# One 128x128 matmul for the level products of two heads in a chunked scan

**Profile.** How to read it: one execution, slowest core, us unless ns; L and a number is a source line. 1 busy time by engine, 2 the same in 40 slices (tenths; PEclk the granted TensorE clock), 3 DMA queues, 4 the chain that set the end, 5 groups by cost and what they waited for, 6 DMA issues and landing times.

```text
span 4167.8 us, 67998 instructions
## 1 busy us (share of the span) xinstructions
PE 3026.0 (73%) x25020; PEld 1449.8 (35%) x25020; DVE 2744.5 (66%) x6901; ACT 1600.3 (38%) x4955; POOL 1518.4 (36%) x1307
## 2 busy tenths in 40 slices
PE   8998878877875555689875868887675576665555
PEld 5645775433321111134421524442241241232111
DVE  2756446776666676667877566787656786756764
ACT  3534232433332332345533344553432463322332
POOL 0000000444344444434534444454444444434443
PEclk9999999999997877799977979998897897888787
DMA  4165004999999999999999999999999999999998
GB/s 171 41 248 227 7 4 159 416 419 420 419 410 420 414 416 420 410 418 414 411 397 390 419 420 419 415 420 413 398 419 421 420 419 417 414 419 419 411 421 334
DMA packets 228426, 1507.71 MB, mean 362 GB/s; under 512 B 31086, under 2 KB 32073, under 8 KB 57601
## 3 DMA queue, kind: packets, MB, share of 16 engines
q0 software_dynamic: 185216, 1343.99, 78.2%
q1 hardware_dynamic: 42440, 159.26, 9.8%
q10 hardware_dynamic: 442, 0.12, 0.0%
HBM read 1500.17 MB, written 3.10 MB: 361 GB/s over the span
## 4 chain that ended last, share of the span: by engine, by line
DMA 46%; PE 19%; DVE 8%; ACT 5%; issue 3%; POOL 3%; SPq 0%; POOLq 0%; PEldq 0%; ACTq 0%; DVEq 0%
DMA t_ring<-in_peer_uv,t_eidx 44%; PE t_ps L2463 9%; DVE t_ring L1791 5%; POOL t_ring L1653 3%; PE t_ps L2341 2%; PE t_ps L2360 2%; ACT t_dg L1982 1%; DMA t_wq<-in_cv_w_pw 1%; ACT t_wgt L1976 1%; PE t_ps L2389 1%; PE t_ps L2419 1%; ACT t_wgt L1971 1%; PE t_ps L2205 1%; PE t_ps L2464 1%; ACT L1971 0%
## 5 line engine op out<-in xcount | busy, mean ns | idle before, releaser
L1653 POOL DMA_INDIRECT t_ring<-in_peer_uv,t_eidx x1280 | 1505.7, 1176 | 2266.7 <-PE t_ps L2466 1751.9
L2463 PE MATMUL t_ps<-t_ring,t_dg 64*64 64x512 f32 x2560 | 1548.8, 736 | 1000.6 <-ACT t_dg L1982 968.0
L1791 DVE SCALAR_TENSOR_TENSOR t_ring<-t_ring,t_hring 128x1024 f32<-128x1024 f32 x1024 | 1255.7, 1226 | 769.4 <-DMA t_ring<-in_peer_uv,t_eidx 766.7
L2466 PE MATMUL t_ps<-t_ring,t_dg 64*64 64x512 f32 x2560 | 1565.5, 743 | 0.0
L2465 PE MATMUL t_ps<-t_ring,t_dg 64*64 64x512 f32 x2560 | 1565.3, 743 | 0.0
L2464 PE MATMUL t_ps<-t_ring,t_dg 64*64 64x512 f32 x2560 | 1565.1, 743 | 0.0
L2463 PEld LDWEIGHTS t_ps<-t_ring,t_dg 64*64 64x64 f32 x2560 | 342.6, 155 | 1988.7 <-issue 1960.5
L1971 ACT ACTIVATE t_wgt<-t_dots 128x2 f32<-128x2 f32 x640 | 130.2, 203 | 1917.3 <-DVE t_ring L1791 1916.4
L1982 ACT ACTIVATE t_dg<-t_eye,t_wgt 128x64 f32<-128x64 f32 x1280 | 376.6, 340 | 1.0 <-ACT t_wgt L1976 0.2
L2466 PEld LDWEIGHTS t_ps<-t_ring,t_dg 64*64 64x64 f32 x2560 | 343.8, 155 | 0.0
L2465 PEld LDWEIGHTS t_ps<-t_ring,t_dg 64*64 64x64 f32 x2560 | 343.6, 155 | 0.0
(11 more groups left out here) (382 smaller groups left out, 4471.1 us busy)
## 6 DMA issues: line engine op xcount, KB each, us to landing
ev_mod_place<-in_mod_w SPq DMA_DIRECT2D x40, 1024.0 KB, 9.4
t_wq<-in_peer_w_q SPq DMA_DIRECT2D x62, 512.0 KB, 8.0
t_ring<-in_peer_uv,t_eidx POOLq DMA_INDIRECT x1280, 13.9
t_wg<-in_cv_w_pw SPq DMA_DIRECT2D x32, 512.0 KB, 7.9
t_wq<-in_cv_w_pw SPq DMA_DIRECT2D x24, 512.0 KB, 8.1
fr_wring<-in_ab_w_in SPq DMA_DIRECT2D x21, 512.0 KB, 3.4
ev_mod_ring<-in_mod_w SPq DMA_DIRECT2D x8, 1024.0 KB, 18.2
t_wg<-in_peer_w_q SPq DMA_DIRECT2D x16, 512.0 KB, 8.0
```

The source lines that it names most:

```text
L1653: pool.indirect_dma_start(ring[:, place[n], :], None, table, bass.IndirectOffsetOnAxis(ap=eidx[:, s % 2, r:r + 1], axis=0)).then_inc(row_i ...
L1791: V.scalar_tensor_tensor(ring[:, place[n], 0:D], ring[:, place[n], 0:D], 1.0, h_of(j), ALU.mult, ALU.mult, accum_out=dots[:, j % 2, r:r + ...
L2463: nc.tensor.matmul(straight[low], diagonal[low], row[low, 0:512], **ends)
L2466: nc.tensor.matmul(crossed[low], diagonal[high], row[high, 512:D], **ends).then_inc(S["used"], 1)
```

**Starting point.**

| what | value |
|---|---|
| time, median of 3 runs | 4170.06 us (4169.2 to 4170.9) |
| span of the profiled execution | 4167.8 us |
| TensorE busy / VectorE / ScalarE, share of the span | 73% / 66% / 38% |
| scan | about 377 to 662 us |
| TensorE busy in 389 to 662 us | 220.78 of 273.00 us |
| instruction queue over the program | 202 packets, 3.31 MB |
| VectorE product with the mask, line 1268, 128x256 | 421 ns each |
| ScalarE copy of a level product, line 1215 | 100 times, 373 ns each |

**Computes.**

```python
def rwkv_scan(r, w, kh, ka, kt, v, s0, reverse):
    def step(s, inp):
        r_t, w_t, kh_t, ka_t, kt_t, v_t = inp
        s = (s * w_t[:, :, None, :]
             - jnp.einsum('bhvk,bhk->bhv', s, kh_t)[..., None] * ka_t[:, :, None, :]
             + v_t[..., None] * kt_t[:, :, None, :])
        return s, jnp.einsum('bhvk,bhk->bhv', s, r_t)
    ...
    s_fin, y = lax.scan(step, s0, xs, reverse=reverse)
```

**Modification.** The triangular matrix of the level products (`AA[..., 1]`) becomes a buffer `AB` in which each column group holds a 128x128 matrix: the two heads' 64x64 matrices stand in opposite corners, and zeros elsewhere. VectorE writes it in one product that reads each element twice, with a mask that is zero in the other two corners. A level product is then four matmuls with 128x128 weights and 64 columns (`opposed`) instead of eight with 64x64 weights. `level` keeps its waits and the transposition at level 0. In TensorE's order the products no longer run beside another step: within a level the second direction's step for the next chunk now comes after both products, and the first product of the next chunk comes after both `finish` steps.

```diff
--- before.py
+++ after.py
@@ -995,7 +995,7 @@
     q1, q2, k1, k2 = (qk[:, n] for n in range(4))
     with ExitStack() as mem:
         sb = lambda n, s=(P, G, NCC, CH), d=F32: mem.enter_context(nc.sbuf_tensor("sc_" + n, list(s), d))
-        AA, BD = sb("AA", (P, 2, G, 2, NCC, CH)), sb("BD", (P, 2, G, 2, NCC, CH))
+        AA, AB0, BD = sb("AA", (P, 2, G, NCC, CH)), sb("AB0", (P, G, NCC, 2, CH)), sb("BD", (P, 2, G, 2, NCC, CH))
         ET, k1T, k2T = (sb(n, (P, 2, G, NCC, CH)) for n in ("ET", "k1T", "k2T"))
         M, W, U = (sb(n) for n in ("M", "W", "U"))
         assert nc.sbuf_base == K.base + 175616
@@ -1003,14 +1003,17 @@
         Sn, Sp, Sl = (sb(n) for n in ("Sn", "Sp", "Sl"))
         raw = parts.raw
         lmask = sb("lmask", (P, 1 + LEVELS, 2, G, CH), mybir.dt.uint8)
+        AB = [AB0, sb("AB1", (P, G, NCC, 2, CH))]
+        pairmask = sb("pairmask", (P, G, 2, CH))
+        assert nc.sbuf_base <= K.base + HEADS_AT
         spare = u[:, 4:8, :].rearrange("p a t -> p (a t)")
         XX = spare[:, 0:2048].rearrange("p (n g w c t) -> p n g w c t", n=2, g=G, w=2, c=NCC)
         V = [b.rearrange("p (g c t) -> p g c t", g=G, c=NCC) for b in (spare[:, 2048:2560], u[:, 14, 0:512])]
         smask, eye = parts.smask, parts.eye
         ps = mem.enter_context(nc.psum_tensor("sc_ps", [P, G, 4, 2, NCC, CH], F32))
         const_in = parts.const_in
-        masks_set, state_in_turned, state_ready, state_copied, state_out_done, x_back = (
-            K.sem("sc_" + n) for n in ("masks_set", "state_in_turned", "state_ready", "state_copied", "state_out_done", "x_back"))
+        masks_set, pairs_cleared, pairs_set, state_in_turned, state_ready, state_copied, state_out_done, x_back = (
+            K.sem("sc_" + n) for n in ("masks_set", "pairs_cleared", "pairs_set", "state_in_turned", "state_ready", "state_copied", "state_out_done", "x_back"))
         per_g = lambda n: [K.sem(f"sc_{n}{g}") for g in range(G)]
         va_done, kT_done, ae_done, bd_done, m_done, t_done, x_done, w_done, u_done, s_done = (
             per_g(n) for n in ("va_done", "kT_done", "ae_done", "bd_done", "m_done", "t_done", "x_done", "w_done", "u_done", "s_done"))
@@ -1111,7 +1114,12 @@
                     X = at(XX[:, i % 2, :, 0], g)
                     if l == 0:
                         yield from heads(region(g, 1), t_done[g], (X, unit), o=1)
-                    yield from heads(region(g, 0), m_done[g], (at(AA[:, i % 2, :, 1], g), X), o=1)
+
+                def opposed(g, i):
+                    for c in range(NCC):
+                        last = nc.tensor.matmul(region(g, 0)[:, c, :], AB[i % 2][:, g, c].rearrange("p j k -> p (j k)"), XX[:, i % 2, g, 0, c, :],
+                                                start=True, stop=True)
+                    last.then_inc(m_done[g], 1)
 
                 def refine(g, i, l):
                     pe.wait_ge(m_set[g], LEVELS * i + l + 1)
@@ -1163,6 +1171,8 @@
                 pe.wait_ge(state_ready, 1 + G)
                 for g in range(G):
                     beside(level(g, 0, 0))
+                for g in range(G):
+                    opposed(g, 0)
                 for i in range(N):
                     ahead = i + 1 < N
                     for g in range(G):
@@ -1175,11 +1185,11 @@
                     for l in range(1, LEVELS):
                         if ahead and l > 1:
                             beside(steps[l - 1](0, i + 1))
-                        beside(level(0, i, l))
+                        for g in range(G):
+                            beside(level(g, i, l))
+                            opposed(g, i)
                         if ahead and l > 1:
-                            beside(level(1, i, l), steps[l - 1](1, i + 1))
-                        else:
-                            beside(level(1, i, l))
+                            beside(steps[l - 1](1, i + 1))
                         for g in range(G):
                             refine(g, i, l)
                     for g in range(G):
@@ -1189,6 +1199,9 @@
                             beside(finish(g, i), level(g, i + 1, 0))
                         else:
                             beside(finish(g, i))
+                    if i + 1 < N:
+                        for g in range(G):
+                            opposed(g, i + 1)
 
             @block.scalar
             def _(act):
@@ -1261,11 +1274,12 @@
                         dve.wait_ge(s_done[g], i - 1)
                         dve.wait_ge(x0_set[g], i - 1)
                     Vx.tensor_copy(V[i % 2][:, g], region(g, 5)).then_inc(va_set[g], 1)
-                    Vx.tensor_tensor(AA[:, i % 2, g, 0], region(g, 4), mask(0, g), ALU.mult).then_inc(va_set[g], 1)
+                    Vx.tensor_tensor(AA[:, i % 2, g], region(g, 4), mask(0, g), ALU.mult).then_inc(va_set[g], 1)
 
                 def first_products(g, i):
                     dve.wait_ge(ae_done[g], i + 1)
-                    Vx.tensor_tensor(AA[:, i % 2, g, 1], region(g, 4), mask(1, g), ALU.mult).then_inc(ae_set[g], 1)
+                    Vx.tensor_tensor(AB[i % 2][:, g], region(g, 4).unsqueeze(2).to_broadcast([P, NCC, 2, CH]),
+                                     pairmask[:, g].unsqueeze(1).to_broadcast([P, NCC, 2, CH]), ALU.mult).then_inc(ae_set[g], 1)
                     Vx.tensor_tensor(ET[:, i % 2, g], region(g, 5), mask(4, g), ALU.mult).then_inc(ae_set[g], 1)
 
                 def second_products(g, i):
@@ -1277,7 +1291,7 @@
                     dve.wait_ge(eye_set[g], i + 1)
                     dve.wait_ge(va_set[g], 2 * (i + 1))
                     dve.wait_ge(ae_set[g], 2 * i + 1)
-                    Vx.copy_predicated(XX[:, i % 2, g, 0], lmask[:, 0, 0, g].unsqueeze(1).to_broadcast([P, NCC, CH]), AA[:, i % 2, g, 0]).then_inc(x0_set[g], 1)
+                    Vx.copy_predicated(XX[:, i % 2, g, 0], lmask[:, 0, 0, g].unsqueeze(1).to_broadcast([P, NCC, CH]), AA[:, i % 2, g]).then_inc(x0_set[g], 1)
 
                 def refined(g, i, l):
                     dve.wait_ge(x_done[g], refined_by(i, l))
@@ -1295,7 +1309,12 @@
                 dve.wait_ge(const_in, 16 * parts.LOADS)
                 for n, buf in enumerate(staging):
                     Vx.tensor_copy(lmask[:].rearrange("p l w g c -> p (l w g c)")[:, n * LM:(n + 1) * LM], buf[:, 0:LM]).then_inc(masks_set, 1)
+                Vx.memset(pairmask[:], 0.0).then_inc(pairs_cleared, 1)
+                dve.wait_ge(pairs_cleared, 1)
+                for e in range(2):
+                    Vx.tensor_copy(pairmask[halves[e], :, 1 - e, :], smask[halves[e], 1]).then_inc(pairs_set, 1)
                 dve.wait_ge(masks_set, 2)
+                dve.wait_ge(pairs_set, 2)
                 Vx.memset(Sp[:], 0.0).then_inc(state_ready, 1)
                 dve.wait_ge(state_in_turned, G)
                 for g in range(G):
```

**After the run.** The kernel now needs 0.97% more time.

The changed kernel takes 4211.06 us (4209.58 to 4222.0) against 4170.48 us; the ratio is 1.0097, 95% interval 1.0084 to 1.011. It is slower by 40.6 us, outside the range of 4156 to 4206 us. The profiled execution is 40.0 us longer. Nearly all of that arises up to the end of the scan.

A forecast was written before the change was run, and what follows sets the result against it. The scan was held by TensorE's work and instruction supply together: 221 us busy + 69 us added = 290 us against 273, less a little for hidden loads, 14 us more: 4184 us, range 4156 to 4206.

The forecast's parts named there:

- the 128x128 loads, not the columns, set the pace of the wide pieces: Level products in the scan: priced by 128x128 loads at 112 ns per load, 119 ns per matmul; 8 pieces cost 0.9 us.
- ten products per chunk cost TensorE about 6.9 us more, 69 us in all: Scan: ten whole-array products cost 9 us per chunk, about 6.9 us more than the old form, 69 us over ten chunks.
- 9 less 2.3: Per chunk of the scan: ten whole-array products at 9 us, against some 2.3 us for the old products not hidden.
- five hidden products per chunk: Scan before: about five of ten products per chunk ran nearly free beside another step; a product alone cost 0.45 to 0.5 us.
- The 3 us taken off for loads that might hide: Scan total: a little taken off the added time because weight loads may partly hide, leaving 14 us more.
- running the products beside other steps was worth something: Scan before: a product using two corners beside another step was nearly free; a whole-array product leaves no corner free.
- the slower pieces and the fewer instructions would swallow the gaps: TensorE in the scan: fewer instructions and slower pieces swallow most of the 52 us of gaps, giving 290 us against 273.
- the 14 us forecast: Whole kernel: 290 us against 273 in the scan, less a little for loads partly hiding, makes it 14 us slower.
- instruction supply alone might set the stretch: Rival for the scan: 1,600 fewer loads and matmuls (8.8%) save 24 us, for 4146 us; faster by over 0.2% given 0.20.
- VectorE's wider mask product adds little: VectorE in the scan: its doubled mask product adds little; no size given.

**Why it became slower, and where the prediction was right or wrong.**

The main cause is the price of the whole-array pieces. In f32 each matmul stands in the trace as two pieces, each a load of weights and a matmul. A level product of 8 pieces of 128x128 takes TensorE about 1.0 us (101.8 us over 100 products) with the whole array to itself; as 16 pieces of 64x64 it took 0.45 to 0.5 us (an estimate from 28 to 33 ns a piece), or next to nothing where two other corners of the array worked on another step. With the old pieces put back in the otherwise unchanged new kernel, the time was 4175.1 us instead of 4211.1: 36 of the 40.6 us lost. The prediction had the direction and this price, but let the added work fill all of TensorE's idle time, and it filled only part.

- That the 128x128 loads, not the columns, set the pace of the wide pieces: borne out. The forecast took 112 ns per load and 119 ns per matmul from pieces elsewhere in the program that stream 128 columns, although the new ones stream only 64. In place they took 127 ns. When 80 of the 100 products streamed 128 columns, the time was 4207.3 us, and pieces took 129 ns with 128 columns and 125 ns with 64. Halving the columns therefore bought next to nothing. That it is the load, and not another fixed price of a whole-array piece, is argued from the loads' busy time, 94.8 of the pieces' 101.8 us; no run took the loads away. The Trainium skill, "TensorE: Matmul & The Clock Gate", LDWEIGHTS (loading the stationary operand), gives a load's time in ns as its number of columns divided by 1.2. For 128 columns this makes 107 ns, an estimate from that page; the trace's loads, 112 ns of busy time each elsewhere in the program and 118 ns in place (94.8 us over 800), lie near it.

- That ten products per chunk cost TensorE about 6.9 us more, 69 us in all: close, and partly by luck. (The terms as written, 9 less 2.3, give 6.7.) Its busy time in the scan rose by 71.3 us, from 220.8 to 292.1. With corner pieces in the new order it rose by 15.8 us, where the forecast's five hidden products per chunk make some 23; the wide pieces account for the other 55, where the forecast makes 46. The two errors nearly cancel. The 3 us taken off for loads that might hide were not there: a piece took 127 ns, more than the 112 to 119 it was priced at.

- That running the products beside other steps was worth something: right in kind, smaller than the price of the pieces. With corner pieces in the new order, TensorE was busy 15.8 us longer than before, yet the whole kernel took only 4.5 us more.

- That the slower pieces and the fewer instructions would swallow the gaps, "most of the 52 us": this step failed. Most of them did go, but the sum had all of them gone: it let the stretch be TensorE's 290 us and nothing more. Measured are 292.1 us of work and 19.4 us of idle time; 32.8 of 52.2 us were swallowed. That accounts for nearly all of the difference of 26.6 us between the 14 us forecast and the 40.6 us measured: 19.4 us of idle time left, 2 us of work more, the 3 us taken off, and about 1.5 us behind the scan. Of the idle time 2.7 us are the wait ahead of the first matmul behind the scan, which is the same before and after (2.65 and 2.66 us) and which no added work could fill; 11.5 us lie in eight gaps of over 0.5 us, where there were 45 such gaps before with 42.4 us.

Where the eight gaps stayed is seen in TensorE's timeline after, of which five rows stand here (start, us, instructions, and in brackets the idle time before):

```profile
396.23 0.21 PE L1053 MATMUL sc_ps<-ev_u,ev_qk 64*64 64x64 f32 x1 [1.58 <-issue]
...
486.82 0.27 PE L1053 MATMUL sc_ps<-ev_u,ev_qk 64*64 64x64 f32 x1 [1.34 <-issue]
...
519.08 0.21 PE L1053 MATMUL sc_ps<-ev_u,sc_BD 64*64 64x64 f32 x1 [1.95 <-issue]
...
553.82 1.44 PE L1120 MATMUL sc_ps<-ev_u,sc_AB 128*128 128x64 f32 x12 [1.22 <-issue]
...
647.26 0.21 PE L1053 MATMUL sc_ps<-ev_u,ev_qk 64*64 64x64 f32 x1 [1.71 <-issue]
```

A gap of 0.8 to 1.95 us remains in eight of the ten chunks, at or right behind the same place: where the step that weighs the state runs beside the one that turns the next chunk's keys, with corner pieces in quick succession. The extra work lies elsewhere, in the wide products of the levels, and did not fill these gaps. Setting 69 us of work against 52 us of idle time as averages over the stretch hid this.

That these gaps are TensorE waiting for its instructions is read from traces; no run changed the supply. No other engine is named as the releaser, and they fall in the middle of a step. The instruction queue moves 3.31 MB in 202 packets before and 3.21 MB in 196 after, and its packets time the gaps: each of the 45 gaps before and of the eight after ended 1.2 to 1.6 us after such a packet had landed. The gap that ended at 519.08 us, for example, followed a packet that landed at 517.71. In the scan no packet starts within 3.2 us of the one ahead of it, so a burst of fast corner pieces may outrun them. The Trainium skill, "Runtime: NRT & Kernel Launch", Instruction fetch mechanics, describes refills of 16 KiB, 256 instructions. 3.31 MB over 202 packets is 16.4 KB each, which agrees.

- That instruction supply alone might set the stretch, so that fewer instructions make it faster (4146 us): refuted: the wide products did not fit within the time of that supply. 800 matmuls fewer went with 40.6 us more, and TensorE was busy for 292.1 of 311.5 us.

- That VectorE's wider mask product adds little: right. With it and the new order in place but corner pieces, all that was left was 4.5 us, for both together.

- Another suspect, the clock, is at most a small part. After the longest gap in the scan, 1.95 us, the granted clock of the profiled execution fell for about 7 us (and once more, for a shorter time, near 650 us). The windows view after:

```profile
517.00:519.00 2.00, 0.13 (x10) 0.00 (x0) 0.00 (x0) 0.02 (x1) 0.00 (x0) 1.00 0.00 0
519.00:519.80 0.80, 0.72 (x37) 0.66 (x36) 0.00 (x0) 0.00 (x0) 0.00 (x0) 0.96 0.00 0
519.80:522.00 2.20, 2.20 (x14) 2.18 (x11) 0.00 (x0) 0.55 (x2) 0.00 (x0) 0.50 0.03 7
522.00:524.00 2.00, 2.00 (x28) 1.88 (x31) 0.00 (x0) 0.67 (x3) 0.00 (x0) 0.50 0.00 0
524.00:527.00 3.00, 3.00 (x89) 2.93 (x82) 1.49 (x3) 1.02 (x4) 0.00 (x0) 0.57 0.03 5
527.00:530.00 3.00, 3.00 (x69) 2.93 (x72) 0.76 (x3) 1.35 (x4) 0.00 (x0) 1.00 0.00 0
```

0.50 is the lower of the two levels, 1.2 GHz. The chunk with this fall took 34.5 us, from ScalarE's copies of U in one chunk to those in the next (506.78 to 541.32 us), the chunk behind it 30.7 us: some 4 us. But in the run with 128 columns in 80 of the products the clock was 1.00 through the whole scan of the profiled execution, the scan was as long (311.0 against 311.5 us), and the kernel still took 4207.3 us.

**What to carry to other kernels.**

Fewer and larger matmuls were not cheaper here, where each brings new weights and few columns: with f32 and 64 columns, a 128x128 piece cost 127 ns, and two 64x64 pieces in separate corners some 56 to 66 ns (28 to 33 each), with two more corners free for other work. Zeros in the other corners were loaded like anything else: 118 ns of busy time per load, against 112 ns for 128x128 loads elsewhere in the program. And when a slower engine is expected to swallow gaps, look at where the gaps lie: here work added in one part of the loop left 11.5 us of gaps in another.

**What the runs showed of the hardware that was not expected.**

Changing between whole-array pieces and corner pieces costs TensorE time: 0.27 us for each round of one wide matmul and one step of corner matmuls. With some 45 of the 100 level products mixed in this way, the kernel took 4245.2 us instead of 4211.1 us.

TensorE's gaps in the scan keep time with the instruction queue: 45 gaps before and eight after, each ending 1.2 to 1.6 us after a packet of that queue had landed.

The whole-array pieces took nearly the same time for 64 and for 128 columns, 125 and 129 ns.
